# The last mixer's state-space norm and gated output product, staged differently

## The edit

In the last mixer only:

- ScalarE squares the eight gated tiles into eight buffers of their own (the output's tiles, not yet in use) as soon as each is there, and TensorE sums six of the squares ahead of the last head's product, the other two behind it.
- All eight tiles of `o_out_g` follow in one piece behind the sums. VectorE copies them out one by one between the steps of the norm, and ScalarE alternates the split of a weight chunk with the high part of a normed tile.
- Chunks 2 to 7 of `o_out_g` are split over the 512 columns that are used, not over 1,024, on ScalarE and GpSimd. The loads stay whole.

```diff
+        for n in range(CHUNKS["o_out_g"] + 2, CHUNKS["o_out_y"]):
+            SPLIT_COLS[n] = 4 * P
+        ALONE = [(CHUNKS[stage] + 2, min(CHUNKS[stage] + 13, N_CHUNKS)) for stage, _ in CLOSING.values()]
+        ALONE = sorted(ALONE + [(CHUNKS["o_out_g"] + 2, CHUNKS["o_out_y"])])
...
 # split_high, ScalarE
-            nc.scalar.activation(weight_parts(n, i, c)[0], RAW[:, (n + c) % 4, :], ACT.Copy).then_inc(high_ready, 1)
+            w = SPLIT_COLS.get(at, DT * P)
+            nc.scalar.activation(weight_parts(n, i, c)[0][:, 0:w], RAW[:, (n + c) % 4, 0:w], ACT.Copy).then_inc(high_ready, 1)
 # pool_stream, GpSimd
-                nc.gpsimd.tensor_tensor(wl, RAW[:, (n + c) % 4, :], wh, ALU.subtract).then_inc(low_ready, 1)
+                w = SPLIT_COLS.get(n + 4 * i + c, DT * P) if isinstance(i, int) else DT * P
+                nc.gpsimd.tensor_tensor(wl[:, 0:w], RAW[:, (n + c) % 4, 0:w], wh[:, 0:w], ALU.subtract).then_inc(low_ready, 1)
             at = begin
-            for stage, _ in CLOSING.values():
-                a, b = CHUNKS[stage] + 2, min(CHUNKS[stage] + 13, N_CHUNKS)
+            for a, b in ALONE:
...
         YO = area(8, 8)
+        YSQ = [YO[:, f, 0:T2] for f in range(DT)]
 # odd_pe, TensorE
+            def squares_pe(f):
+                pe.wait_ge(sq_in, 4 + f + 1)
+                mm(G[:, 4, :], ones[:, :], YSQ[f], start=(f == 0), stop=(f == DT - 1)).then_inc(sum_in, 1)
...
+                if h == SSM_HEADS - 1:
+                    for f in range(6):
+                        squares_pe(f)
                 pe.wait_ge(st["o_m"], h + 1)
...
-            product(pe, CHUNKS["o_out_g"], 4, YH, YL, kt=4, follow=True)
-            norm_pe(pe, "ssm", T2)
-            product(pe, CHUNKS["o_out_g"] + 4, 4, YH, YL, kt=4, follow=True)
+            squares_pe(6)
+            squares_pe(7)
+            for c in (0, 4):
+                product(pe, CHUNKS["o_out_g"] + c, 4, YH, YL, kt=4, follow=True)
             close_pe(pe, "oddp", XH, XL, SPLIT_AT["ssm"][0])
 # odd_act, ScalarE
-            act_idle(act, n, 2)
-            norm_act(act, "ssm", [XBC[:, f, 0:T2] for f in range(DT)], T2, lambda: act_idle(act, n + 2, 2), st["o_z"])
-            act_idle(act, n + 4, 2)
-            split_act(act, "ssm", [XH[:, f, 0:T2] for f in range(DT)], T2)
-            act_idle(act, n + 6, 2)
+            for f in range(DT):
+                act.wait_ge(st["o_z"], f + 1)
+                nc.scalar.activation(YSQ[f], XBC[:, f, 0:T2], ACT.Square).then_inc(sq_in, 1)
+            act.wait_ge(var_in, 2)
+            nc.scalar.activation(SCR[:, 5, 0:T2], SCR[:, 4, 0:T2], ACT.Sqrt).then_inc(std_in, 1)
+            for f in range(DT):
+                split_high(act, n + f + 2, 0, 0)
+                act.wait_ge(h_ready, READY_AT["ssm"] + f + 1)
+                nc.scalar.activation(XH[:, f, 0:T2], SCR[:, 2 + f % 2, 0:T2], ACT.Copy).then_inc(h_high, 1)
 # odd_dve, VectorE
-            take_copy(dve, n, 4, YO)
-            norm_dve_stats(dve, "ssm", T2, D)
-            norm_split_dve(dve, [XBC[:, f, 0:T2] for f in range(DT)], gains("ssm_norm", 0),
-                           [XH[:, f, 0:T2] for f in range(DT)], [XL[:, f, 0:T2] for f in range(DT)], T2,
-                           SPLIT_AT["ssm"][0])
-            take_copy(dve, n + 4, 4, YO[:, 4:8, :])
+            dve.wait_ge(sum_in, 4 + DT)
+            ts(SCR[:, 4, 0:T2], G[:, 4, :], 1.0 / D, EPS, ALU.mult, ALU.add).then_inc(var_in, 1)
+            take_copy(dve, n, 1, YO)
+            dve.wait_ge(std_in, 2)
+            nc.vector.reciprocal(SCR[:, 4, 0:T2], SCR[:, 5, 0:T2])
+            dve.drain()
+
+            def normed(f):
+                stt(SCR[:, 2 + f % 2, 0:T2], XBC[:, f, 0:T2], vec("ssm_norm", f), SCR[:, 4, 0:T2], ALU.mult,
+                    ALU.mult).then_inc(h_ready, 1)
+
+            normed(0)
+            normed(1)
+            for f in range(DT):
+                if f + 1 < DT:
+                    take_copy(dve, n + f + 1, 1, YO[:, f + 1:f + 2, :])
+                dve.drain()
+                dve.wait_ge(h_high, SPLIT_AT["ssm"][0] + f + 1)
+                tt(XL[:, f, 0:T2], SCR[:, 2 + f % 2, 0:T2], XH[:, f, 0:T2], ALU.subtract).then_inc(h_low, 1)
+                if f + 2 < DT:
+                    dve.drain()
+                    normed(f + 2)
             dve.drain()
```

More of the change, by code:

```diff
@@ L256, in build @@
                    "f2p": ("ffn2_down2", 6), "oddp": ("o_out_y", 8), "f3p": ("ffn3_down2", 6)}
-        RESIDENT, FREE_AT = {}, {}
+        RESIDENT, FREE_AT, SPLIT_COLS = {}, {}, {}
         for name, (stage, _) in CLOSING.items():
@@ L413, in take_scaled_add @@
             fours(dve, count, step)
[L416 to L452, removed]
         def split_act(act, name, his, w, start=0):
@@ L460, in split_act @@
                 nc.scalar.activation(hi, tmp, ACT.Copy).then_inc(h_high, 1)
[L462 to L480, removed]
         SPLIT_AT, READY_AT = {}, {}
```

## The computation

```python
    y = (y_f + y_b + xs * D_skip[:, None]).reshape(b, S, SSM_INNER)     # 16 heads of 64
    y = rms_norm(y * silu(z), norm_w)                                   # the state-space output norm
    return concatenate([g, y], axis=-1) @ w_out                         # g: 512 wide, y: 1024 wide

    # around it, in the layer
    m = odd_mixer(rms_norm(x, nw[2]), ...)
    x = x + rms_norm(m, nw[3])
    x = x + 0.5 * rms_norm(swiglu(rms_norm(x, nw[4]), ...), nw[5])
```

## Baseline

| | before |
|---|---|
| time, median of 3 runs | 3993.34 us (3988.49 to 3994.52) |
| profiled execution: time, span | 3997.27 us, 3995.5 us |
| mean granted TensorE clock | 0.962 |
| TensorE matmul, weight load busy | 3743.4 us (94%), 3180.1 us (80%) |
| VectorE, ScalarE, GpSimd busy | 1852.2 us (46%), 1254.8 us (31%), 1363.5 us (34%) |
| chain that ended last, by engine | PE 78%, issue 9%, DVE 8%, ACT 2% |

### Profiler output for the unedited kernel

One profiled execution on the slowest core, in us unless ns is written; L12 is line 12 of the kernel. 1 busy time (PEld: TensorE's weight loads), 2 busy tenths in 40 slices (PEclk: granted clock), 3 DMA queues, 4 the chain that ended last, 5 costly groups with the idle time before them and its releaser, 6 DMA issues.

```text
span 3995.5 us, 54705 instructions
## 1 busy us (share of the span) xinstructions
PE 3743.4 (94%) x20771; PEld 3180.1 (80%) x20771; DVE 1852.2 (46%) x2349; ACT 1254.8 (31%) x1996; POOL 1363.5 (34%) x547
## 2 busy tenths in 40 slices
PE   8888899999998899999998999998999888889998
PEld 8776699999984788888887788887888766568887
DVE  2562235445455455562327652226232689644225
ACT  3532222222224222232223442224222333633222
POOL 3221134444330244434443124443444400043443
PEclk9988899999998799999999999999999999999999
DMA  3110022222220122222222112222222222022222
GB/s 144 64 64 32 22 72 82 90 90 90 80 69 1 43 90 95 95 82 94 93 95 90 38 64 90 95 95 79 95 95 95 80 71 71 7 90 69 95 95 84
DMA packets 86569, 307.96 MB, mean 77 GB/s; under 512 B 9584, under 2 KB 11888, under 8 KB 86256
## 3 DMA queue, kind: packets, MB, share of 16 engines
q1 hardware_dynamic: 85968, 304.28, 22.1%
q10 hardware_dynamic: 416, 1.05, 0.1%
HBM read 303.19 MB, written 2.10 MB: 76 GB/s over the span
## 4 chain that ended last, share of the span: by engine, by line
PE 78%; issue 9%; DVE 8%; ACT 2%; DVEq 2%; POOL 0%; ACTq 0%; DMA 0%; SPq 0%; POOLq 0%
PE psum L364 64%; PE psum L636 4%; PE psum L674 1%; DVE resid L885 1%; PE psum L1390 1%; DVE arena L1161 1%; PE psum L1377 1%; DVE arena L1266 1%; DVE square_sum L860 1%; PE psum L654 1%; PE psum L933 1%; PE psum L1621 1%; PE psum L1879 1%; DVEq L884 1%; PE psum L946 1%
## 5 line engine op out<-in xcount | busy, mean ns | idle before, releaser
L328 POOL TENSOR_TENSOR w_lo<-w_raw,w_hi 128x1024 fp32r<-128x1024 f32 x484 | 1212.4, 2506 | 2344.7 <-ACT w_hi L320 2344.7
L320 ACT ACTIVATE w_hi<-w_raw 128x1024 fp32r<-128x1024 f32 x508 | 537.9, 1059 | 1901.8 <-PE psum L364 1889.7
L364 PE MATMUL psum<-x_hi,w_hi 128*128 128x512 f32 (+1 forms) x2744 | 908.7, 360 | 43.3 <-DVE w_lo L2474 31.7
L364 PE MATMUL psum<-x_lo,w_hi 128*128 128x512 f32 (+1 forms) x2744 | 905.5, 358 | 0.0
L364 PE MATMUL psum<-x_hi,w_lo 128*128 128x512 f32 (+1 forms) x2744 | 901.2, 357 | 0.0
L364 PE MATMUL psum<-y_hi,w_hi 128*128 128x264 f32 (+1 forms) x2288 | 641.3, 331 | 40.0 <-DVE arena L1298 17.6
L364 PE MATMUL psum<-y_lo,w_hi 128*128 128x264 f32 (+1 forms) x2288 | 642.4, 331 | 0.0
L364 PE MATMUL psum<-y_hi,w_lo 128*128 128x264 f32 (+1 forms) x2288 | 639.3, 330 | 0.0
L364 PEld LDWEIGHTS psum<-x_hi,w_hi 128*128 128x128 f32 x2744 | 488.9, 189 | 133.1 <-DVE w_lo L2474 38.0
L364 PEld LDWEIGHTS psum<-x_lo,w_hi 128*128 128x128 f32 x2744 | 486.5, 189 | 78.8 <-issue 1.4
L364 PEld LDWEIGHTS psum<-x_hi,w_lo 128*128 128x128 f32 x2744 | 487.3, 189 | 76.9
(11 more groups left out here) (449 smaller groups left out, 4379.9 us busy)
## 6 DMA issues: line engine op xcount, KB each, us to landing
w_raw<-in_weights SPq DMA_DIRECT2D x567, 512.0 KB, 3.2
resid<-in_xT SPq DMA_DIRECT2D x8, 264.0 KB, 7.9
out_dram<-resid SPq DMA_DIRECT2D x16, 128.0 KB, 1.7
arena<-in_lru_w SPq DMA_DIRECT2D x1, 1024.0 KB, 10.1
rope_sb<-in_rope SPq DMA_DIRECT2D x1, 528.0 KB, 11.7
mats<-in_mats SPq DMA_DIRECT2D x1, 512.0 KB, 10.2
rope_sb<-in_rope ACTq DMA_DIRECT2D x1, 512.0 KB, 4.1
y_space<-in_pool_inv ACTq DMA_DIRECT2D x1, 512.0 KB, 4.7
```

Of the source, the lines that this page charges most:

```text
L320: nc.scalar.activation(weight_parts(n, i, c)[0], RAW[:, (n + c) % 4, :], ACT.Copy).then_inc(high_ready, 1)
L328: nc.gpsimd.tensor_tensor(wl, RAW[:, (n + c) % 4, :], wh, ALU.subtract).then_inc(low_ready, 1)
L364: last = mm(o[:, a, :], wt[:, k * P:k * P + P], x[:, k, a * (w // banks):(a + 1) * (w // banks)], start=(k == 0 and p == 0), stop=(k == kt ...
```

## Forecast, written ahead of the run

TensorE should bind but waits on the norm's chain. The second product starting 13 us earlier and 1.5 us from an unfallen clock sum to -14.5 us, giving 3979 us, range 3973.5 to 3985.

## Timing with the edit

The edit hardly moved the run time (-0.37%).

| | before | with the change |
|---|---|---|
| time, median of 10 runs each | 3993.93 us (3985.9 to 3998.36) | 3975.48 us (3969.59 to 3984.18) |
| ratio of the runs, 95% interval | | 0.9963 (0.9951 to 0.9974) |
| span of the profiled execution | 3995.5 us | 3971.3 us |

The ratio is a gain of 14.8 us (0.0037 x 3993.93), with an interval of 10.4 to 19.6 us. It goes with the means of the runs; the medians lie 18.45 us apart, as the ten runs with the change fall into a lower and an upper group.

A forecast was written before the change was run, and what follows sets the result against it.

The forecast's parts named there:

- Six sums ahead of the last head hold it up by some 4.5 us: On TensorE, six column sums of 0.95 us each end near 3502.6, so the last head starts some 4.5 us late.
- The first piece at 11.6 us into the stretch: After the last head, its gate, square and last sum, about 4 us together, the first gated piece starts near 3506.8.
- Eight pieces take 22.9 us: On TensorE, the eight pieces of the gated output product need 2.86 us each, 22.9 us in all.
- A gap of about 2 us ahead of the fourth piece: The fourth piece's weight split waits for a normed tile behind the 3.35 us reciprocal, which follows piece 0's copy: about 2 us.
- 0.8 us ahead of the second product: The second product's first weights, still split over 1,024 columns, take 2.40 us on GpSimd after piece 6; about 0.8 us shows.
- The second product starts on a clock that has not fallen: The second output product's first piece, 7.2 us before against 5.7 for two half pieces, saves 1.5 us more.
- The second product's first tile takes 5.7 us once it starts: The second output product's first piece was expected at 5.7 us, as two half pieces take, instead of 7.2.
- The rival, VectorE held beside GpSimd eight times over: VectorE's subtractions beside GpSimd splits lose 1.7 us each; with the head's delay 18 us lost, about 3997 us; chance slower 0.03.

## Review

### Why the prediction was right about the gain, and where its sum was off

The prediction was a gain of 14.5 us, to 3979 us; measured were 3975.48 us and a ratio worth 14.8 us (10.4 to 19.6). Inside one trace the gain is 12.6 us, taken from the matmuls of the last head but one to VectorE's first add of the second output product (57.48 us before, 44.89 after). So the sum was about 2 us too large there, and that 14.5 lies so close to 14.8 is in part luck: the interval is 9 us wide. The sum also gave no term to the two parts of the change that turned out to matter most. It took for granted that eight pieces of the gated product follow one another at 2.86 us each.

**The main cause.** Two parts of the change make most of the gain: the splits of the gated product's weight chunks over 512 columns (narrow splits), not over 1,024 (whole splits), and the alternation of splits and copies with the normed tiles' parts on ScalarE and VectorE. Put into the kernel before by themselves, with the pieces and the sums in their old places, they bring this stretch from 57.48 to 48.23 us, 9.25 of the 12.59. The narrow splits alone give 4.72 us and timed 0.9986 (0.9976 to 0.9996). The alternation alone gives 3.18 and timed 0.9997 (0.9986 to 1.0008), which can't be told from no gain: the whole splits then fall beside VectorE's work and stretch it. Undoing the narrow splits in the changed kernel costs 6.56 us. The other 3.3 us come with the rest: the squares in buffers of their own, the place of the norm's sums and the eight pieces in a row. With all of it kept but the pieces put four and four around the last two sums, the stretch is 45.71 us, so 2.5 of the 3.3 are there without the eight pieces in a row. With all eight sums behind the last head and ahead of the pieces it is 44.49, so the six early sums are not what gains. Which of the rest makes the 2.5 us no run separates. The eight pieces in a row are worth only 0.8 us as built, because the changed kernel loses 3.5 us to a gap among them and the clock behind it; with VectorE's reciprocal ahead of its first copy, which takes both away, the stretch is 41.36 us.

**Why narrow splits matter so much.** They act in two ways. A split is on TensorE's path where it outlasts a piece: a whole one takes 1.06 us on ScalarE and 2.40 on GpSimd, a narrow one 0.63 and 1.29, against 2.86 us. With whole splits in the new order TensorE waits 7.4 us for GpSimd's low parts in five waits, against 2.7 in two. And a GpSimd split holds VectorE: with whole splits an instruction of 0.75 us that begins within 0.04 us of one lasts 2.94 to 2.95 us, and ends 0.55 us behind the split. A copy out of PSUM, where TensorE's results land, kept its 0.69 us in the kernel before, though it lay wholly inside a whole split. The Trainium skill, SBUF — State Buffer, section "Who interferes with whom", says that a VectorE instruction with two inputs in SBUF, the memory of the tiles, contends with a GpSimd instruction that reads SBUF, as its second input comes through the shared read interface, and it calls the shared ports an exclusive lock. This case's traces agree, with 2.95 us for the two-input instruction beside a split and 0.69 us for the copy. By its recorded start the VectorE instruction was first, by 0.04 us, and it still was the one held.

**Step by step.**

- *Six sums ahead of the last head hold it up by some 4.5 us.* Right: 6.87 us into the stretch instead of 2.81, 4.1 us late. What the prediction did not draw from it is that these early sums gain nothing: with all eight behind the last head the stretch was 44.49 us.
- *The first piece at 11.6 us into the stretch (3506.8 on the time axis of the trace before).* 10.80 measured.
- *Eight pieces take 22.9 us.* 22.96 measured in a kernel without the gap below; with the change 26.48, of which 1.83 is the gap and some 1.5 the clock behind it.
- *A gap of about 2 us ahead of the fourth piece, since the reciprocal stands behind a copy, and 0.8 us ahead of the second product.* Right: 1.83 and 0.89 us.
- *The second product starts on a clock that has not fallen, and 1.5 us is saved on its first tile.* This step failed. The clock did not fall ahead of the second product any more, but the term was mis-sized, 0.5 us measured for 1.5, and the clock fell elsewhere, behind the 1.83 us gap that the prediction itself had put there: 0.50 granted from 3506.30 to 3509.70. Eight matmuls took 3.38 us there (3506.36 to 3509.74) instead of 8 x 0.23 = 1.84, so 1.5 us of clock loss was moved and not saved; the prediction had no term for it. With VectorE's reciprocal put ahead of its copy of the first piece the gap and the fall were both gone, and the stretch fell by 3.53 us, to 41.36: the gap and what followed it cost nearly twice its own length.
- *The second product's first tile takes 5.7 us once it starts.* 6.72 us measured, against 7.22 before: TensorE waits 0.48 us for a low part on the way. Ahead of that part on VectorE a low part took 2.58 us and the making of a normed tile 2.72, each beside a whole split of the second product's weights on GpSimd.
- *The rival, VectorE held beside GpSimd eight times over for 18 us of loss.* The mechanism is there but the narrow splits keep it short: seven of the eight low parts took 0.69 to 1.79 us, one 2.58. With whole splits it and the waits for weights cost 6.56 us. The 18 us were also added up wrongly: they hold the 4.5 us delay of the last head, which the sum of 14.5 already had. Eight times 1.7 us alone are 13.6, and the time would have been about 3992 us, not 3997.

The sum as measured: the second product starts 12.1 us earlier (50.26 to 38.17 us into the stretch) and its first tile is 0.5 us shorter, where 13 and 1.5 were forecast. The eight pieces with their gap and clock lasted 3.6 us longer than 22.9, where a gap of about 2 us was forecast.

### What to carry to other kernels

Where a helper engine prepares operands for the next stage beside a chain on VectorE, count its work twice: as latency ahead of the matmul, and as time in which VectorE's instructions with two inputs in SBUF stand still. Here, cutting such work to the columns that are used was worth more by itself than the reordering (4.72 against 3.18 us), and the reordering, which moved the uncut work beside the chain, gained nothing clear in the timed runs. And ask of a gap that you forecast on TensorE what it does to the clock: here 1.83 us of idle time was followed by 3.4 us at half clock.

### What the runs showed of the hardware that was not expected

- A gap of 1.83 us was followed by the clock's fall to 0.50. The gap of 1.73 us ahead of the last head in the kernel before was not: the piece right behind it started with a matmul of 0.50 us and went on at 0.40. Nor was a gap of 2.57 us in the changed kernel with whole splits, behind which 1.00 was granted from 3518.6 to 3524.5. So the length of a gap alone does not tell here whether the clock falls, and what else decides is not shown.
- VectorE's 0.75 us instruction beside a GpSimd split of 2.35 us lasted 2.94 us and ended 0.55 us behind the split, so at most some 0.2 us of its work can have run beside it.
